# Stick-breaking values split per head into high and low halves, projections on three banks, one bank per diff output slot, down blocks three steps behind

## The edit

- The product of weights and values of a stick-breaking tile was one f32 matmul: 128 value columns (two heads) against 260 weight columns (two heads), of which the two diagonal blocks were used. It becomes two fp32r matmuls, one per head: the stationary operand holds the high and low halves of this head's values side by side (64 + 64), the moving one the high and low halves of its weights (130 + 130). VectorE adds all four blocks of a head (`y_of`), two of them from partitions 64 to 127 into partitions 0 to 63, and writes Y.
- The weights' high half is a second exponential on ScalarE, the low half a subtraction on GpSimd. The values' high halves are written by ScalarE and their low halves by VectorE.
- The value product comes ahead of the next scores in a step. It uses banks 7 and 3, so that projections from the third stick-breaking key block on rotate over banks 0 to 2.
- A stick-breaking value block is projected in one go over both weight slots, in eight parts of 24 matmuls, instead of two passes of four parts of 24.
- A diff output slot writes its two 130-column halves to one bank, read by one copy.
- `down` runs three blocks behind `a` instead of two, and the last splits are spread over the last blocks.

```diff
+DOWN_LAG = 3
-        if f >= 2:
-            one("down", f - 2)
-    s.extend([("down", f) for f in range(NF - 2, NF)])
+        if f >= DOWN_LAG:
+            one("down", f - DOWN_LAG)
+    s.extend([("down", f) for f in range(NF - DOWN_LAG, NF)])
...
         his, los = split_to(len(SPLIT))
-        steps += [("gelu", NF - 1), ("product", NF - 1)] + his + los
-        for f in range(NF - 2, NF):
+        steps += [("gelu", NF - 1), ("product", NF - 1)]
+        for f in range(NF - DOWN_LAG, NF):
             stream()
+            steps += his[:1] + los[:1]
+            his, los = his[1:], los[1:]
...
# ScalarE, sb
                         act.wait_ge(b_ar, x + 1)
+                        act.activation(WX[:, x % 3, 0, :], WF[:, x % 3, :], ACT.Exp).then_inc(b_wh, 1)
+                        act.wait_ge(b_wh, x + 1)
                         act.activation(WF[:, x % 3, :], WF[:, x % 3, :], ACT.Exp).then_inc(b_we, 1)
# GpSimd, sb
+                        pool.wait_ge(b_we, x + 1)
+                        pool.tensor_tensor(WX[:, x % 3, 1, :], WF[:, x % 3, :], WX[:, x % 3, 0, :].bitcast(f32),
+                                           ALU.subtract).then_inc(b_wl, 1)
# VectorE
+                        if fam == "s":
+                            dve.wait_ge(v_hi, 4 * i + part + 1)
+                            for x in range(2):
...
+                                last = dve.scalar_tensor_tensor(value_los(i, k), got, rr[:, 2, k:k + 1],
+                                                                value_his(i, k).bitcast(f32), ALU.mult, ALU.subtract)
+                def y_of(p):
+                    for r in range(2):
+                        b = (7, 3)[r]
+                        dve.tensor_reduce(YT[0:64, 0, :], PS[64:P, b, 0:2 * Q].rearrange("p (a q) -> p q a", a=2),
+                                          AX.X, ALU.add).then_inc(b_y1, 1)
+                        dve.wait_ge(b_y1, 2 * p + r + 1)
+                        dve.tensor_tensor(YT[0:64, 1, :], PS[0:64, b, Q:2 * Q], YT[0:64, 0, :], ALU.add).then_inc(b_y2, 1)
+                        dve.wait_ge(b_y2, 2 * p + r + 1)
+                        last = dve.tensor_tensor(Y[64 * r:64 * r + 64, NH + p, :], PS[0:64, b, 0:Q], YT[0:64, 1, :],
+                                                 ALU.add)
+                    last.then_inc(b_y, 1)
# TensorE, sb: moved ahead of the scores of s + 4
+                        pe.wait_ge(b_wl, x + 1)
...
+                        for r in range(2):
+                            last = pe.matmul(bank((7, 3)[r], 2 * Q),
+                                             VS[p // 2][:, j, p % 2, 2 * r * 64:(2 * r + 2) * 64],
+                                             WX[:, x % 3, :, r * Q:(r + 1) * Q],
+                                             start=j == KT - 1, stop=j == 0)
-                        last = pe.matmul(bank(7, 2 * Q), VB[p // 2][:, j, c:c + P], WF[:, x % 3, :],
-                                         start=j == KT - 1, stop=j == 0)
```

More of the change, by code:

```diff
@@ L212, in build @@
         KB = [sbuf(two, f"K{i}", [P, 2, S], f32r) for i in range(4)]
-        VB = [sbuf(two, f"V{i}", [P, KT, 2 * P]) for i in range(2)]
+        four = ExitStack()
+        VS = [sbuf(four, f"VS{i}", [P, KT, NPAIR // 2, 2 * P], f32r) for i in range(2)]
+        four.close()
+        VB = []
+        for i in range(2):
+            VB.append(sbuf(two, f"V{i}", [P, KT, 2 * P]))
+            sbuf(two, f"V{i}_upper", [P, KT, 2 * P])
         three = ExitStack()
@@ L231, in build @@
         WF = sbuf(three, "WF", [P, 3, 2 * Q])
+        WX = sbuf(three, "WX", [P, 3, 2, 2 * Q], f32r)
+        YT = sbuf(three, "YT", [P, 2, Q])
         SPR = sbuf(three, "SPR", [P, 4, 2, 2 * Q], f32r)
@@ L304, in build @@
         b_sh, b_sl, b_ti = sem("b_sp_hi"), sem("b_sp_lo"), sem("b_suffix")
-        b_ar, b_we = sem("b_arg"), sem("b_weight")
-        b_av, b_y, b_yl = sem("b_av"), sem("b_y"), sem("b_y_last")
+        b_ar, b_wh, b_we, b_wl = sem("b_arg"), sem("b_weight_hi"), sem("b_weight"), sem("b_weight_lo")
+        v_hi, b_y1, b_y2 = sem("pr_values_hi"), sem("b_y_crossed"), sem("b_y_added")
+        b_av, b_y = sem("b_av"), sem("b_y")
         m_sg, m_td0 = sem("m_sigmoid"), sem("m_diff_gated")
@@ L343, in multiplied @@
                 halves = [m for m in range(n + 1) if SLOTS[m][0] == "V" and SLOTS[m][3] == 0]
-                return (p_half, len(halves)) if i == 0 else (p_mm, group_of[n, 3] + 1)
-            if kind in ("Q", "gate"):
+                return (p_half, len(halves)) if i == 0 and SLOTS[n][1] == "d" else (p_mm, group_of[n, 3] + 1)
+            if kind in ("Q", "gate", "diff_out"):
                 return p_mm, group_of[n, 0] + 1
-            if kind == "diff_out":
-                return p_mm, group_of[n, 1] + 1
             if kind == "sb_out":
@@ L373, in build @@
         groups, group_of = [], {}
-        turn = 0
+        turn, turns, sb_from = 0, 4, SLOTS.index(("K", "s", 2))
         for n, s in enumerate(SLOTS[:FIRST_OUT]):
+            if n == sb_from:
+                turn, turns = groups[-1][4] + 1, 3
             if s[0] == "K":
@@ L378, in build @@
                     group_of[n, c] = len(groups)
-                    groups.append(("K", s[1], s[2], c, (turn + c) % 4))
+                    groups.append(("K", s[1], s[2], c, (turn + c) % turns))
                 turn += 2
@@ L383, in build @@
                     group_of[n, b] = group_of[n - 1, b] = len(groups)
-                    groups.append(("V", s[1], s[2], b, (6, 7, 4, 5)[b] if s[1:3] == ("d", 0) else (turn + b) % 4))
+                    groups.append(("V", s[1], s[2], b, (6, 7, 4, 5)[b] if s[1:3] == ("d", 0) else (turn + b) % turns))
+                turn += 4
             elif s[0] == "diff_out":
[L386 to L389, removed]
+                group_of[n, 0] = len(groups)
+                groups.append(("diff_out", None, s[1], 0, turn % turns))
+                turn += 1
             elif s[0] in ("Q", "gate"):
                 group_of[n, 0] = len(groups)
-                groups.append((s[0], s[1], s[-1], 0, turn % 4))
+                groups.append((s[0], s[1], s[-1], 0, turn % turns))
                 turn += 1
@@ L431, in project @@
             in_reach = sum(1 for m in SPLIT if m < n + RAW_A)
-            his, los = split_to(min(done_or_begun + PAIRS - 1, in_reach, SPLIT.index(LAST_VALUE) + 1))
+            whole = SLOTS[n][:2] == ("V", "s")
+            held = whole and SLOTS[n][3]
+            his, los = split_to(min(done_or_begun + PAIRS - 1 - held, in_reach, SPLIT.index(LAST_VALUE) + 1))
             steps.extend(his)
@@ L436, in project @@
                 los = []
-            parts = 4 if kind in "KV" and n > 1 else 1
+            parts = 8 * SLOTS[n][3] if whole else 4 if kind in "KV" and n > 1 else 1
+            if not parts:
+                steps.extend(los)
             for part in range(parts):
@@ L450, in project @@
                     late.append(group_of[n, part // 2])
-                elif kind == "V" and SLOTS[n][3] == 1:
+                elif whole and part % 2:
+                    late.append(group_of[n, part // 2])
+                elif kind == "V" and not whole and SLOTS[n][3] == 1:
                     late.append(group_of[n, part])
-                elif kind in ("Q", "gate"):
+                elif kind in ("Q", "gate", "diff_out"):
                     late.append(group_of[n, 0])
-                elif kind == "diff_out":
-                    late.extend([group_of[n, 0], group_of[n, 1]])
         def diff_pair(u):
@@ L548, in build @@
         for f in range(NF):
-            ahead = ("down", f - 1) if f else ("b", B_GROUP + 1)
+            spare = f + B_GROUP >= NF
+            ahead = ("down", f - DOWN_LAG + 1 + spare) if f + 1 >= DOWN_LAG else ("b", f + B_GROUP + 1)
             his, los = split_to(SPLIT.index(SLOTS.index(ahead)) + 1)
@@ L552, in build @@
             stream(*([("gelu", f - 1), ("product", f - 1)] if f else []), ("read_a", f))
-            steps += los[:1] + his[1:]
+            steps += los[:1] + his[1:2]
             if f == 0:
@@ L562, in build @@
             steps.append(("conv", f))
-            steps += los[1:]
-            if f >= 2:
+            steps += his[2:] + los[1:]
+            if f >= DOWN_LAG:
                 stream()
         his, los = split_to(len(SPLIT))
-        steps += [("gelu", NF - 1), ("product", NF - 1)] + his + los
-        for f in range(NF - 2, NF):
+        steps += [("gelu", NF - 1), ("product", NF - 1)]
+        for f in range(NF - DOWN_LAG, NF):
             stream()
+            steps += his[:1] + los[:1]
+            his, los = his[1:], los[1:]
         assert n == NS
@@ L604, in so_banks, with value_his, value_los @@
             return PS[:, b:b + 2, 0:Q]
+        def value_his(u, k):
+            return VS[u][:, k, :, :].rearrange("p a (r s c) -> p (a r) s c", r=2, s=2)[:, :, 0, :]
+        def value_los(u, k):
```

(92 more changed lines are left out.)

## The program it belongs to

```python
h = rms_norm(x, norm_mix_g)
proj = h @ w_in        # diff q, k, v | sb q, k, v | two gates
z = einsum('bqhd,bkhd->bhqk', q, k) * scale          # 8 heads of 64
log_keep = where(causal, log_sigmoid(-z), 0.0)
after = cumsum(log_keep, reverse=True) - log_keep
w = where(causal, exp(log_sigmoid(z) + after), 0.0)
y_sb = einsum('bhqk,bkhd->bqhd', w, v)
merged = sigmoid(gate0) * (y_diff @ w_branch_diff) + sigmoid(gate1) * (y_sb @ w_branch_sb)
x = x + merged @ w_out
h = rms_norm(x, norm_ffn_g)
up = h @ w_ffn_up      # a | b, 22 blocks of 128 each
x = x + (gelu(conv(up_a)) * up_b) @ w_ffn_down
out = rms_norm(x, norm_final_g)
```

## Baseline

| what | value |
|---|---|
| time, median of 3 | 450.23 us (449.61 to 450.55) |
| the profiled execution: its time, span of its slowest core | 448.61 us, 446.5 us |
| TensorE busy in the span | 434.1 us (97%) |
| VectorE, ScalarE, GpSimd busy | 256.5, 208.3, 13.5 us |
| granted TensorE clock, 8 cores | 0.991 to 0.998 |
| share of TensorE in the chain that ended last | 89% |
| value product of the tiles, L1501, 64 records | 19.2 us busy |
| exponential of a tile on ScalarE, L817 | 413 ns each |
| softplus combination of a tile on VectorE, L1117 | 422 ns each |
| the one GpSimd operation on two tensors, 128x512, L1264 | 1262 ns |
| projections of 256 columns, L1349, 768 records | 96.8 us busy |

### One profiled run, no edit

How to read it: one execution, slowest core, us unless ns; L and a number is a source line. 1 busy time by engine, 2 the same in 40 slices (tenths; PEclk the granted TensorE clock), 3 DMA queues, 4 the chain that set the end, 5 groups by cost and what they waited for, 6 DMA issues and landing times.

```text
span 445.4 us, 7682 instructions; the slowest of 8 cores (444.8 to 446.5 us)
## 1 busy us (share of the span) xinstructions
PE 434.1 (97%) x2974; PEld 392.5 (88%) x2974; DVE 256.5 (58%) x568; ACT 208.3 (47%) x413; POOL 13.5 (3%) x26
## 2 busy tenths in 40 slices
PE   8999999999999999999999999999999999999992
PEld 7689987799977999887999999999999988888981
DVE  3695625664134440266764766742474887777773
ACT  5773423323324223337354553523286676676554
POOL 1014000100000010000000000000000000000001
PEclk9999999999999999999999999999999999999998
DMA  7993040241101100211220099997899999999501
GB/s 219 276 302 105 1 142 1 96 124 65 49 0 49 47 2 1 96 56 39 95 97 0 1 274 314 328 347 221 250 315 305 298 338 331 335 312 338 187 1 47
DMA packets 21475, 71.32 MB, mean 160 GB/s; under 512 B 2424, under 2 KB 3868, under 8 KB 21440
## 3 DMA queue, kind: packets, MB, share of 16 engines
q1 hardware_dynamic: 21152, 70.32, 49.2%
q10 hardware_dynamic: 288, 0.52, 0.6%
HBM read 70.31 MB, written 0.52 MB: 159 GB/s over the span
## 4 chain that ended last, share of the span: by engine, by line
PE 89%; DMA 4%; DVE 3%; ACT 2%; SPq 1%; issue 1%; DVEq 0%; ACTq 0%
PE PS L1349 20%; PE PS L1330 14%; PE PS L1374 10%; PE PS L1552 8%; PE PS L1572 7%; PE PS L1609 5%; PE PS L1531 3%; PE PS L1501 3%; DMA XT<-in_xt 3%; PE PS L1416 3%; PE PS L1303 2%; PE PS L1489 2%; PE PS L1472 2%; PE PS L1516 2%; PE PS L1447 2%; PE PS L1364 2%
## 5 line engine op out<-in xcount | busy, mean ns | idle before, releaser
L1349 PE MATMUL PS<-WA,HT 128*128 128x256 f32 x768 | 96.8, 284 | 0.0
L1349 PEld LDWEIGHTS PS<-WA,HT 128*128 128x128 f32 x768 | 93.0, 188 | 1.9 <-issue 1.2
L1330 PE MATMUL PS<-HT,WA 128*128 128x512 f32 x288 | 70.9, 398 | 0.0
L1330 PEld LDWEIGHTS PS<-HT,WA 128*128 128x128 f32 x288 | 53.1, 188 | 12.8 <-issue 0.7
L1552 PEld LDWEIGHTS PS<-H,RBW 128*128 128x128 f32 x288 | 34.9, 190 | 1.4
L1552 PE MATMUL PS<-H,RBW 128*128 128x130 f32 x288 | 35.2, 275 | 0.0
L690 ACT ACTIVATE WA<-RA 128x1024 fp32r<-128x1024 f32 x22 | 23.1, 1051 | 21.4 <-DMA RA<-in_weights 13.4
L919 DVE TENSOR_TENSOR WA<-RA,WA 128x1024 fp32r<-128x1024 f32 x22 | 26.8, 1219 | 9.8 <-ACT WA L690 9.6
L1374 PEld LDWEIGHTS PS<-HQ,RA 128*128 128x128 f32 x256 | 30.2, 190 | 0.5
L1374 PE MATMUL PS<-HQ,RA 128*128 128x130 f32 x256 | 30.6, 274 | 0.0
L1112 DVE TENSOR_TENSOR WF<-ZC,PS 128x260 f32<-128x260 f32 x32 | 13.6, 424 | 27.7 <-PE PS L1472 27.7
(11 more groups left out here) (169 smaller groups left out, 713.0 us busy)
## 6 DMA issues: line engine op xcount, KB each, us to landing
RBW<-in_weights SPq DMA_DIRECT2D x72, 512.0 KB, 10.0
RA<-in_weights SPq DMA_DIRECT2D x48, 512.0 KB, 7.1
XT<-in_xt SPq DMA_DIRECT2D x7, 512.0 KB, 12.4
RA<-in_weights SPq DMA_DIRECT2D x4, 256.0 KB, 7.5
XO<-in_xt SPq DMA_DIRECT2D x1, 520.0 KB, 14.6
BT<-in_rel_win SPq DMA_DIRECT2D x1, 512.0 KB
GF<-in_norm_final_g SPq DMA_DIRECT2D x1, 512.0 KB, 8.8
XT<-in_xt ACTq DMA_DIRECT2D x1, 256.0 KB, 5.0
```

Source lines behind the costliest of these rows:

```text
L1330: last = pe.matmul(bank(groups[g][4]), w[:, i, k, :], HT[:, j, k, c * 512:(c + 1) * 512], start=k == 0 and i == j, stop=k == KT - 1 and i ...
L1349: last = pe.matmul(PS[:, groups[g][4], x * 256:(x + 1) * 256], HT[:, j, 4 * kh + k, kt * P:(kt + 1) * P], w[:, i, k, :], start=kh == 0 and ...
```

## On the chip

The edit saved 0.76% of the run time.

The kernel after takes 446.15 us (median; 449.92 us for the kernel before beside it). The ratio is 0.9924, with a 95% interval of 0.9904 to 0.9945: about 3.4 us faster. The profiled execution took 446.50 us.

What follows compares the result with a forecast made beforehand. TensorE was taken to set the pace, busy all 20.00 us from 240 to 260 us. From 450.2 us, minus 6.6 (value product), minus 1.5 (end), plus 1.5 (small waits), gives 443.6 us, range 441.3 to 448.5.

Steps and rivals of the forecast that it cites:

- The cost of the value product: Stick-breaking tiles: f32 product about 0.45 us, two fp32r matmuls about 0.24; saves 0.21 us a tile, 6.6 us over 32.
- The small waits: Tile steps: weights mostly ready in time, but product earlier and some steps close together; 1.5 us taken off the gain.
- the strongest case against the gain: Value stretch: exponentials, subtraction and VectorE over 80% busy delay TensorE 0.3 us or more a step; about 452 us; slower 0.08.
- Down three blocks behind: Kernel's end: one more down block, about 1.5 us, fills most of the last one's 2.19 us weight wait; saves 1.5 us.

## Looking back

### Why the prediction came out as it did

The kernel got 3.4 us faster because two fp32r matmuls replaced an f32 one in each of 32 tiles, which alone is worth about 6 us in the stick-breaking stage, and because the last down blocks come 0.76 us earlier. The gain is no larger because VectorE's list puts new work ahead of what TensorE needs next at two places; this alone took 2.5 to 2.6 us back. Where "early" and "late" cores are named, late ones are the three or four of the eight on which a weight slot landed late in this stage.

**The cost of the value product: right in size, partly by luck, as its reading was wrong.** The prediction read 0.68 us from the old product to the next suffix matmuls, took off one fp32r pair and got 0.45 us for the f32 product, 0.21 us of saving a tile and 6.6 us in all. A run with nothing changed but the product gained 6.06 us in the stage that holds all tiles (127.40 to 121.34 us; time ratio 0.9871), or 5.8 us where early cores are compared with early and late with late. Yet that run, with the short product, shows 0.67 us at the same place: two tiles' steps follow each other directly there, and the second one's first matmul starts 0.05 to 0.06 us after a VectorE operation ends, with the long product and with the short one. That the difference came near the cost is luck. A whole step with a projection in it shows the saving, 0.22 us (4.13 to 3.91 us).

**The small waits: this is the step that failed, in size and in place.** The prediction took off 1.5 us for waits and looked for them in the weights' readiness and in steps that follow each other closely. The stage gave back 3.54 us of its 6.06 us (2.9 us on the early cores, 3.6 us on the late ones). The main cause is VectorE's order of work at two places, not its load and not the longer chain of the weights. The new low half of the values and the four-part sums queue on VectorE ahead of what TensorE needs next. At the first score of the first pair of heads, VectorE idles 7.60 us for the new read-out of a value group; that read-out of 0.88 us and a weight split of 1.21 us, which the kernel before had done 3.6 us earlier, then stand before a query read-out of 0.28 us. The score starts 0.96 us late. At the first value product of the third pair, the sums and three softplus operations stand before the last value group; TensorE waits 1.15 us there and the step is 1.36 us longer. With the last value group moved ahead of the softplus operations and the split moved behind the query, all work otherwise the same, the stage took 2.60 us less (2.54 on the early cores, 2.60 on the late ones; ratio to the kernel before 0.9868 instead of 0.9924), and neither wait was left. The busy share did not warn of it: VectorE is 83% busy from 240 to 260 us, and there the profile shows TensorE busy throughout.

**The chain of exponential, exponential, subtraction: much less than the strongest case against the gain had it.** That case priced it at 0.3 us or more a step and the result at 452 us. Without the second exponential and the subtraction the stage is 1.14 us shorter in all, 0.50 us on the early cores and 1.20 us on the late ones. One place is seen: the very first value product waited 0.5 us for GpSimd on the four late cores, where ScalarE began a late weight slot's split only at 202.15 to 203.20 us. The pieces nearly add up: the stage with the short product alone, plus the two orders, plus this chain gives 121.31 + 2.54 + 0.50 = 124.35 us on the early cores (124.23 measured) and 121.87 + 2.60 + 1.20 = 125.67 us on the late ones (125.50 measured).

**Down three blocks behind: 0.76 us instead of 1.5 us.** The prediction held that one more down block would fill most of the 2.19 us wait of the last one. The last a block did begin 1.46 us earlier, counted from the stick-breaking branch projection, but the wait is still 2.0 us (and one of 0.26 us before it is gone), since what the last down block waits for, the split of its weights behind the last product, came only 0.76 us earlier. With the lag set back to two the end was again 128.88 us after the branch projection, not 128.12 us. The wait belongs to a chain on VectorE and ScalarE that begins with the a block, and of TensorE work put into it only half came off the time. Why VectorE reads the last a blocks later after their start (2.9 us instead of 2.1 us) is read from the trace, where one earlier step has two weight splits on VectorE (1.22 us each) instead of one; no run tried this. That VectorE paces the end was to be seen beforehand: its read-outs of the last four a blocks are 3.3 us apart in the kernel before as well (423.22, 426.55, 429.86 and 433.17 us).

**The sum.** Predicted 443.6 us, measured 446.15 us, inside the range of 441.3 to 448.5 us. The forecast gain was 6.6 us, about twice the measured one: the waits were sized 2.0 us too small, the end 0.74 us too large, the product 0.5 us too large. From the traces: -6.06 + 3.54 - 0.76 = -3.3 us, against -3.4 us by the ratio.

### What to carry to other kernels

When work moves from a full engine to engines with room, look not at their load but at the one or two places where the full engine needs something that is new in their queue, and put that first: here two operations moved within one list were worth 2.5 to 2.6 us, as much as the stage had gained. Read the cost of a matmul over a whole step that has no wait in it; start-to-start distances where two dependent groups follow each other contain the wait of the second. Where a wait at the end is the tail of a chain on other engines, deferring work into it can give less than the wait: here 1.46 us were deferred and 0.76 us gained. Starting or thinning the chain is what remains to try; no run here did.

### What the runs showed of the hardware

Some VectorE operations are held up beside GpSimd. The groups of L1143 and L1158 in the kernel after, then the same lines without the subtraction on GpSimd:

```profile
L1158 DVE SCALAR_TENSOR_TENSOR AB<-ZC,AB 128x260 f32<-128x260 f32 x31 | 15.3, 493 | 1.8 <-ACT AB L849 1.7
...
L1143 DVE TENSOR_SCALAR AB<-ZC 128x260 int32<-128x260 int32 x30 | 11.8, 392 | 1.5 <-ACT ZC L834 0.4
```

```profile
L1156 DVE SCALAR_TENSOR_TENSOR AB<-ZC,AB 128x260 f32<-128x260 f32 x31 | 13.1, 424 | 0.7 <-ACT AB L847 0.6
...
L1141 DVE TENSOR_SCALAR AB<-ZC 128x260 int32<-128x260 int32 x30 | 8.8, 292 | 1.5 <-ACT ZC L834 0.4
```

They fall back from 493 to 424 ns and from 392 to 292 ns. The operation that also reads PSUM (L1150) is not slower: 421 ns with the subtraction, 423 ns in the kernel before (L1112). One case singly: a cast of 128x260 that otherwise takes 0.30 us ran from 259.45 to 260.17 us, 0.72 us, beside a GpSimd subtraction that ran from 259.18 to 260.02 us. It works the other way, too: the GpSimd subtraction that began at 208.19 together with a weight split of 1.22 us on VectorE took 1.82 us instead of 0.74. The Trainium skill (page "SBUF — State Buffer", section "SBUF: two separate sides") describes an exclusive lock on the port pair that these engines share, with the later one fully blocked; this case's trace agrees with it. Over the tiles these two lines cost VectorE 2.2 and 3.0 us (15.3 against 13.1, 11.8 against 8.8); the stage as a whole is only 1.14 us shorter without the subtraction and the second exponential, so most of it was off TensorE's path.

The granted clock at the very end differs from core to core for the same wait. TensorE idles 2.0 us before the last down block on every core of the kernel after. In the profiled execution the block then took 1.64 to 1.67 us on six cores and 2.74 and 2.79 us on two. On the slowest core the clock had gone to its lower level (1.2 GHz) by 436 us:

```profile
434.00:435.00 1.00, 0.00 (x0) 0.00 (x0) 0.68 (x1) 0.98 (x2) 0.00 (x0) 1.00 0.00 0
435.00:436.00 1.00, 0.40 (x1) 0.36 (x2) 0.54 (x1) 0.58 (x1) 0.00 (x0) 0.89 0.00 0
436.00:437.00 1.00, 1.00 (x4) 0.75 (x3) 0.00 (x0) 0.00 (x0) 0.00 (x0) 0.50 0.00 0
```

The seventh number is the granted clock: full at 434, half from 436 us on. In the kernel before, the same block took between 1.65 and 2.93 us by core. So about 1 us of a single core's span comes and goes with this block, and the starts of matmuls, taken on all cores, tell kernels apart better than the spans do.
